# Two waits on GpSimd in the seven-product loops of a decoder trunk

**Profile.** One profiled execution on the slowest core, in us unless ns is written; L12 is line 12 of the kernel. 1 busy time (PEld: TensorE's weight loads), 2 busy tenths in 40 slices (PEclk: granted clock), 3 DMA queues, 4 the chain that ended last, 5 costly groups with the idle time before them and its releaser, 6 DMA issues.

```text
span 1986.4 us, 31460 instructions
## 1 busy us (share of the span) xinstructions
PE 1930.9 (97%) x12113; PEld 1688.2 (85%) x12113; DVE 1387.8 (70%) x1499; ACT 802.2 (40%) x1076; POOL 524.5 (26%) x397
## 2 busy tenths in 40 slices
PE   9999999999999899999999999999999979999998
PEld 7888888888878799997888999997887769999787
DVE  6544333378966899998445899996447589999623
ACT  5422222255545444444233444444235444344423
POOL 1312220113713344441110344431011034444000
PEclk9999999999999999999999999999999999999999
DMA  6343323343311233333344333333350223333321
GB/s 193 103 124 103 94 73 102 111 149 101 100 58 43 64 85 106 102 88 102 87 116 151 85 106 99 91 107 88 94 209 22 64 64 85 105 105 89 123 96 64
DMA packets 313981, 196.27 MB, mean 99 GB/s; under 512 B 18543, under 2 KB 304896, under 8 KB 313394
## 3 DMA queue, kind: packets, MB, share of 16 engines
q1 hardware_dynamic: 309872, 182.29, 31.8%
q10 hardware_dynamic: 3138, 9.79, 1.4%
q0 software_dynamic: 896, 3.16, 0.4%
HBM read 188.75 MB, written 6.46 MB: 98 GB/s over the span
## 4 chain that ended last, share of the span: by engine, by line
PE 73%; DVE 14%; issue 6%; POOL 3%; ACT 2%; DMA 1%; DVEq 0%; SPq 0%; ACTq 0%; POOLq 0%
PE ps L680 23%; PE ps L682 22%; PE ps L681 22%; DVE w_lo L2298 6%; POOL tri L3265 2%; POOL tri_tmp L3263 1%; DVE hid_lo L2520 1%; DVE w_lo L2208 1%; DVE sums L2289 1%; PE ps L1442 1%; PE ps L1468 1%; DVE rstd L2223 1%; DVE w_lo L2304 0%; ACT w_hi L1533 0%; PE ps L1453 0%
## 5 line engine op out<-in xcount | busy, mean ns | idle before, releaser
L680 PE MATMUL ps<-x_hi,w_hi 128*128 128x256 f32 (+1 forms) x1790 | 601.7, 336 | 29.0 <-DVE w_lo L2298 25.4
L682 PE MATMUL ps<-x_hi,w_lo 128*128 128x256 f32 (+1 forms) x1790 | 586.4, 328 | 0.0
L681 PE MATMUL ps<-x_lo,w_hi 128*128 128x256 f32 (+1 forms) x1790 | 586.0, 327 | 0.0
L680 PEld LDWEIGHTS ps<-x_hi,w_hi 128*128 128x128 f32 x1790 | 341.1, 191 | 77.8 <-issue 34.3
L2208 DVE TENSOR_TENSOR w_lo<-raw,w_hi 128x2048 fp32r<-128x2048 f32 (+2 forms) x113 | 245.4, 2172 | 176.2 <-ACT w_hi L1533 176.2
L682 PEld LDWEIGHTS ps<-x_hi,w_lo 128*128 128x128 f32 x1790 | 341.4, 191 | 29.1
L681 PEld LDWEIGHTS ps<-x_lo,w_hi 128*128 128x128 f32 x1790 | 341.7, 191 | 26.5 <-issue 0.5
L1533 ACT ACTIVATE w_hi<-raw 128x2048 fp32r<-128x2048 f32 (+2 forms) x114 | 189.0, 1658 | 424.3 <-PE ps L682 423.4
L680 PE MATMUL ps<-t_x,w_hi 128*128 128x256 f32 x792 | 225.0, 284 | 2.9 <-DVE t_x L2270 2.9
L681 PE MATMUL ps<-t_x,w_hi 128*128 128x256 f32 x792 | 224.8, 284 | 0.0
L682 PE MATMUL ps<-t_x,w_lo 128*128 128x256 f32 x792 | 224.5, 283 | 0.0
(11 more groups left out here) (376 smaller groups left out, 3095.9 us busy)
## 6 DMA issues: line engine op xcount, KB each, us to landing
raw<-in_ffn_w_gate_up SPq DMA_DIRECT2D x174, 512.0 KB, 5.0
raw<-in_ffn_w_down SPq DMA_DIRECT2D x48, 384.0 KB, 3.9
raw<-in_ffn_w_down SPq DMA_DIRECT2D x48, 320.0 KB, 3.2
raw<-in_gdn_w_in SPq DMA_DIRECT2D x26, 512.0 KB, 4.8
raw<-in_ffn_w_down SPq DMA_DIRECT2D x20, 512.0 KB, 4.6
raw<-in_w_out SPq DMA_DIRECT2D x16, 512.0 KB, 4.5
raw<-in_kv_w SPq DMA_DIRECT2D x12, 512.0 KB, 4.4
raw<-in_mem_w_kv SPq DMA_DIRECT2D x8, 512.0 KB, 4.1
```

The source lines that it names most:

```text
L680: nc.tensor.matmul(dst, hi, xh, start=first, stop=False)
L681: nc.tensor.matmul(dst, hi, xl, start=False, stop=False)
L682: return nc.tensor.matmul(dst, lo, xh, start=False, stop=last)
```

**Timings so far.**

- time, median of 3 runs: 1988.91 us (1988.36 to 1989.27)
- the profiled execution: its time, its span: 1988.13 us, 1986.4 us
- TensorE matmul busy: 1930.9 us, 97%
- VectorE busy: 1387.8 us, 70%
- ScalarE busy: 802.2 us, 40%
- GpSimd busy: 524.5 us, 26%
- VectorE busy in 1147 to 1357 us, within the second of the three stages: 206.47 of 210 us

**Task.**

```python
def rmsnorm(x, gain):
    y = x32 * lax.rsqrt(jnp.mean(x32 * x32, axis=-1, keepdims=True) + EPS)
    return y * gain

def swiglu(x, w_gate_up, w_down):
    gate, up = jnp.split(x @ w_gate_up, 2, axis=-1)
    return (jax.nn.silu(gate) * up) @ w_down

h = h + 0.5 * swiglu(rmsnorm(h, ffn1_norm[l]), ffn1_w_gate_up[l], ffn1_w_down[l])
...
h = h + 0.5 * swiglu(rmsnorm(h, ffn2_norm[l]), ffn2_w_gate_up[l], ffn2_w_down[l])
```

**Patch.** In the loop of the three stages GpSimd waits twice more. The product of unit n-1 waits until VectorE has made the fourth sum of unit n+1 (`dve_sum` counts second and fourth sums, two to a unit), and the third sum of unit n+1 waits until VectorE has cut the low part of that unit's direct blocks (`direct_lo`). The order of GpSimd's instructions and all other engines' programs stay.

```diff
                 elif kind == "up":
-                    sums_used = (NP + 1) * seven_index(name)
+                    x = seven_index(name)
+                    sums_used = (NP + 1) * x
...
                         first_sum(u, n + 1, sums_used + n + 2, i)
                         if n:
+                            pool.wait_ge(dve_sum, 2 * (NP * x + n + 1) + 2 + 4 * i)
                             product(n - 1, 1 - j, i)
+                        pool.wait_ge(direct_lo, NP * x + n + 2 + 2 * i)
                         third_sum(u, n + 1, i)
```

**Estimate beforehand.** VectorE was taken to pace the three loops at 10.60 us a unit, with TensorE's 10.08 us the next limit. Saving 63 times 0.45 to 0.52, 28 to 33 us, gave 1960 us, range 1953 to 1973.

**Outcome.** The kernel now needs 1.8% less time.

The kernel takes 1952.68 us (median of 4 runs, 1951.5 to 1953.97) against 1989.09 us before (4 runs, 1988.36 to 1989.64). The ratio is 0.9817, 95% interval 0.98 to 0.9834: 36.4 us less. The profiled execution took 1953.79 us; its span is 1952.0 us, 34.4 us less than the span of before. It is one of the two longer of the four runs, and the other two are some 2.3 us shorter.

What follows compares the result with a forecast made beforehand.

Steps and rivals of the forecast that it cites:

- main mechanism: Steady loop of the three stages: VectorE paces at 10.60 us, about 2.2 us of it waits; freed, TensorE's 10.08 us paces.
- Where the work was put: Product behind fourth sum, third sum behind direct cut: VectorE needs some 8.6 us, about 10.0 if the product holds the cut.
- The path of the third sum: Third sum ends about a microsecond later in the period, still ahead of ScalarE's rounding, so added waits lie off the path.
- The feared case: Third sum collides with VectorE's next SBUF cut, delaying rounding and following unit 0.3 us each, 63 times: about 2008 us; slower 0.04.
- the sum: Three loops of some 21 periods, 63 times 0.45 to 0.52 us, give 28 to 33 us less: 1960 us expected.
- the first steps of each stage: Start of each of the three stages: held by other waits, these steps may give less than the steady periods; no size given.
- The loops' term: Three stage loops: 63 periods save 0.45 to 0.52 us each, 28 to 33 us in all.
- The low figure, 0.45: Lower end of the saving per period in the three loops, in us; about 0.5 us was said to be available.

**Why the prediction was right in its main mechanism and short in its size.**

**What paced the loop.** The prediction said that VectorE paced the three loops at 10.60 us a unit, that TensorE needs 10.08, and that about 2.2 us of VectorE's period were waits for GpSimd's instructions on SBUF. The runs bear this out: the hold-ups of VectorE by GpSimd are the main cause of the measured 36.4 us. In the kernel before, VectorE's second and fourth sums took 1.78 and 1.67 us; after the change they take 0.68 and 0.69 us, which is 2.1 us less a unit, and the unit takes 10.08 us. With GpSimd's two instructions cut to a sixteenth of their columns (the rest of their work left out) and no wait added, the kernel took 1953.3 us, as fast as the changed one, and its unit took 10.08 us too: what cost the time was the hold-up, not the order.

**Exclusive, not shared.** The trace shows the hold as one whole instruction behind another. Before, GpSimd's product ended at 766.78 us and VectorE's second sum, started at 765.54, ended 0.54 us behind it; the third sum ended at 768.49 and the fourth sum 0.54 us behind that. It works both ways: with the product's wait alone the third sum took 2.81 in place of 1.30 us, since VectorE's direct cut was running. A VectorE instruction that reads PSUM and one SBUF tile took its usual 0.69 us beside GpSimd's first sum. The Trainium skill, page "SBUF — State Buffer", section "SBUF: two separate sides", says that VectorE and GpSimd share one pair of SBUF ports as an exclusive lock for a whole instruction, when a VectorE instruction with two SBUF inputs meets a GpSimd instruction that reads SBUF; this case's trace agrees with it in the numbers just given.

**Where the work was put.** The prediction said that the holds that remain would not matter, since VectorE needs some 8.6 us of a unit, and even with the product holding the direct cut about 10.0. (Its own terms, 10.60 less 2.2, give 8.4; with the narrow instructions VectorE needed 8.6 us.) So it came: the cut takes over 2.5 us in 46 of the 66 units, held by about 1 us, and VectorE still idles, for instance 0.45 us ahead of the cut at 764.57. It goes further than was said: each wait alone takes the whole gain (1951.82 us with the product's wait, 1952.71 us with the third sum's, 1952.68 us with both). VectorE had to lose about 0.52 us a unit; each wait takes away one hold of about 1 us, so either is enough, and the second has nothing left to buy.

**The path of the third sum.** The prediction said that the third sum would end ahead of ScalarE's rounding, which waits for TensorE's end of unit. That was wrong by a little: in the changed kernel the third sum is what comes last. ScalarE's idle time ahead of that rounding, after the change:
```profile
768.87 1.06 ACT L1601 ACTIVATE w_hi<-sums 128x1024 fp32r<-128x1024 f32 x1 [1.96 <-POOL sums L3176]
```
The third sum ended at 768.75, so it is a new wait. It costs nothing: the rounding ends at 769.93 and VectorE does not read it before 771.68. The feared case, in which the third sum collides with VectorE's next SBUF cut, also occurs (the cut of the sums took about 2.25 us in place of 1.21 in 12 of the 66 units) and is absorbed by VectorE's room: TensorE never stops in 720 to 840 us, where such units lie.

**The step that failed: the sum.** It had one term, 63 periods at 0.45 to 0.52 us, 28 to 33 us, to be lowered for the first steps of each stage, and from it 1960 us. The time is 1952.68 us, just below the low end of 1953. The loops' term was put too low, and a term was missing.

The period gave its full 0.52 us, and the stages together 32.3 us in the profiled pair, near the top of the term. (The low figure, 0.45, is what TensorE's 6.7 us of waits make over 15 waits; one of these was 2.8 us, the others in the steady loop some 0.3 us, and a period loses more than its wait.) The first steps gave no less, and nothing had to be taken off for them: in the first stage the first and third direct cuts start 30.07 us apart before and 28.98 after. All of this came in the first of the two steps, in which the second sum took 0.69 in place of 1.75 us.

There was no term for what lies behind the loops. TensorE's waits at the entry of the first two down stages fell from 2.6 us each to 1.6 and 1.7 us, and the one in the third from 3.65 to 2.92 us, since VectorE leaves the loop less far behind TensorE (by 1.1 us at the first entry, by 1.0 at the third). The three stretches behind the stages are 3.2 us shorter.

The profiled pair differs by 34.4 us (32.3 and 3.2, less 1.1 ahead of the stages, where nothing was changed). The forecast of 1960 lies 29.1 us below the 1989.09 measured before. So of the 7.3 us between 1960 and 1952.68 some 3.2 are the loops (32.3 in place of 29.1) and 3.2 the missing term. The rest, 0.9, is the balance of two amounts that no run ties to the change: the 1.1 us ahead of the stages, and 2.0 us by which the medians differ more than the profiled pair. Without them the time would have come out at 1953.6 us, just inside the range.

**What stays open.** The medians differ by 36.4 us, 2.0 us more than the profiled pair. About half of this is that the profiled run of before, 1988.13 us, lies 1.0 us below its median. The other half is that the runs of the changed kernel lie in two groups, at 1951.5 and 1953.9 us, with the profiled run in the longer group. In that run TensorE's granted clock was 0.97 over the end of the third stage and the entry of its down stage, so for a part of it at 1.2 in place of 2.4 GHz; in the profiled run of before it was 0.97 around the same entry, and with the product's wait alone (1951.84 us) it was 1.00. The changed kernel, then the product's wait alone, from 1806 to 1866 us (the granted clock is the third number from the end):
```profile
1806.00:1866.00 60.00, 57.09 (x306) 49.02 (x305) 34.93 (x42) 27.30 (x39) 4.46 (x3) 0.97 0.31 105
```
```profile
1806.00:1866.00 60.00, 57.89 (x318) 49.93 (x317) 35.67 (x41) 27.85 (x39) 4.06 (x3) 1.00 0.30 105
```
From the first matmul of that down stage to the end of the span the two take 134.4 and 132.0 us. TensorE had waited 2.92 us at that entry in the one and 2.11 us in the other. The profiled run with the third sum's wait alone had 0.97 there at 1952.88 us, and the one with the narrow GpSimd instructions and no wait 1.00 at 1953.17 us, so the clock of this stretch alone does not sort the runs. Nor does the mean clock of a whole run: it was 0.994 in a run of 1951.57 and in one of 1953.97 us. What makes the two groups was not tried.

**What to carry to other kernels.**

An engine that looks fully busy may be waiting inside its instructions: compare the duration of equal instructions that do and do not run beside the other engine (0.68 against 1.78 us for 512 columns here) before taking its busy share for work. To free the pacing engine it is enough to remove as much hold as the next limit lies below it; here one wait on GpSimd, the engine with idle time, would have done, and a second gave nothing. When an engine in a loop is relieved, count the hand-over to the next stage as a term of its own: it gave 3.2 us beside the loops' 32.3.

**What the runs showed of the hardware.**

A GpSimd instruction on a sixteenth of the columns is not a sixteenth as long: in the run with 32 of the 512 columns and no wait the product and the third sum took 0.25 us each where no VectorE instruction ran beside them (at 694.40 and 694.61 us), against 1.29 us unheld with 512. In the loop of the same run the product took 0.38 us and the third sum 0.76 us; each ended 0.11 us behind a sum of VectorE that had started ahead of it (the product at 764.55, the second sum at 764.44; the third sum at 765.27, the fourth sum at 765.16), so what they took above 0.25 us reads as a hold. When both engines wanted SBUF at nearly the same moment either could be first: in the changed kernel the product started 0.17 us ahead of the direct cut in one unit and ran through (1.29 us), and in the unit before it started 0.08 us behind the cut and was held (2.83 us).
